# Seven block products for eight in six projection units, with block sums on GpSimd

### Which function is being tuned?

```python
def project(h, w_in):
    B, T, _ = h.shape
    p = h @ w_in                      # 1024 -> 3584 columns
    ...
    na_q, na_k, na_v, ret_q, ret_k, ret_v, ret_g, diff_q, diff_k, diff_v

def latent_layer(x, ...):
    h = x * (1 + scale1) + shift1
    ... = project(h, p['w_in'])
    na_o = na_latent(...)             # neighbourhood attention, with a masked bias
    ret_o, _, _ = retention_bidir(...)
    diff_o = diff_attn(...)
    y = merge_mixers(na_o, ret_o, ret_g, diff_o, p, lam_init)
    x = post_norm_residual(x, y, gate1, p['ln1_w'], p['ln1_b'])
    return channel_sublayer(x, shift2, scale2, gate2, p)
```

### Which lines change?

Six units are taken as couples (6, 7), (8, 9) and (10, 11). For each couple tile 0 is multiplied as before. Tiles 1 and 2, the two halves of the width and the two units make a 2x2 by 2x2 block product, which is formed from seven block products in place of eight (a Strassen-Winograd scheme). They run as four jobs, `quarter` 0 to 3, of two, two, two and one products of four matmuls. GpSimd forms four sums of the rows' blocks per layer and four sums of the weights' blocks per couple; VectorE adds the products from PSUM into `pn`. The sums take four ring places per layer.

```diff
+COUPLES = (6, 8, 10)
+QUARTER = 4
+    def couple(u):
+        return [("pN", u + 1, 0), ("pN", u, 0)] + [("quarter", u, n) for n in range(QUARTER)]
-    beside += [("pN", u, t) for u in (6, 7) for t in range(TILES)] + [("nkc", 0, None)]
+    beside += couple(6) + [("nkc", 0, None)]
-    beside += [("pN", u, t) for u in range(U_RET, U_RQ) for t in range(TILES)]
+    beside += [x for u in COUPLES[1:] for x in couple(u)]
...
-    loads += [("win", u) for u in range(IN_UNITS)] + early_units(l + 1)
+    for u in range(IN_UNITS):
+        if u == COUPLES[0]:
+            loads.append(("sums", 0))
+        if u in COUPLES:
+            loads.append(("sums", u))
+        loads.append(("win", u))
+    loads += early_units(l + 1)
...
+            def quarter(l, u, n, out):
+                def rows(k, t):
+                    return hT[:, 4 * k:4 * k + 4, t * P:(t + 1) * P]
+                s = row_sums(l)
+                sums_known(pe, l, u, (1, 1, 2, 3)[n])
+                parts = (((rows(0, 1), half_of(l, u, 0)), (s[:, 1], weight_sums(l, u, 1))),
+                         ((rows(1, 1), half_of(l, u, 1)), (s[:, 0], weight_sums(l, u, 0))),
+                         ((s[:, 2], weight_sums(l, u, 2)), (s[:, 3], half_of(l, u + 1, 1))),
+                         ((rows(1, 2), weight_sums(l, u, 3)),))[n]
+                for k, (left, right) in enumerate(parts):
+                    for c in range(CH // 2):
+                        mm = pe.matmul(out[:, UCOL * k:UCOL * (k + 1)], left[:, c, :], right[:, c, :],
+                                       start=(c == 0), stop=(c == CH // 2 - 1))
+                return mm
...
+                elif kind == "quarter":
...
+                    if where == 0:
+                        chain.link(dve.tensor_copy(c11, half(0, c11)))
+                        ins = dve.tensor_tensor(c21, half(1, c21), c11, ALU.add)
+                    elif where == 1:
+                        dve.tensor_tensor(c11, half(0, c11), c11, ALU.add)
...
+                        ins = dve.tensor_tensor(c12, half(1, c12), c21, ALU.add)
+                    elif where == 2:
+                        dve.tensor_tensor(c22, half(0, c22), c12, ALU.add)
+                        dve.tensor_tensor(c21, half(0, c21), c21, ALU.add)
+                        ins = dve.tensor_tensor(c12, half(1, c12), c12, ALU.add)
+                    else:
+                        ins = dve.tensor_tensor(c21, c21, half(0, c21), ALU.subtract)
...
+            def sums_of_rows(l):
...
+                pool.tensor_tensor(s[:, 0], a21, a22, ALU.add).then_inc(sums_ready.sem, 1)
...
+                pool.tensor_tensor(s[:, 3], a12, s[:, 1], ALU.subtract).then_inc(sums_ready.sem, 1)
+            def sums_of_weights(l, u, n):
...
+                elif n == 2:
+                    pool.wait_ge(job_ready.sem, job_ready.at(l, JOB_NO["pN", u + 1, 0] + 1))
+                    left, right = half_of(l, u + 1, 1), half_of(l, u + 1, 0)
+                else:
+                    pool.wait_ge(job_ready.sem, job_ready.at(l, JOB_NO["quarter", u, 0] + 1))
+                    left, right = weight_sums(l, u, 1), half_of(l, u, 1)
+                pool.tensor_tensor(out, left, right, ALU.subtract).then_inc(sums_ready.sem, 1)
...
                 wait_drained(pool, l, JOB_NO["xT", 2, 1])
+                sums_of_rows(l)
+                sums_of_weights(l, COUPLES[0], 0)
+                sums_of_weights(l, COUPLES[0], 1)
+                sums_of_weights(l, COUPLES[0], 2)
+                sums_of_weights(l, COUPLES[0], 3)
+                sums_of_weights(l, COUPLES[1], 0)
+                sums_of_weights(l, COUPLES[1], 1)
                 pool.wait_ge(rope_done.sem, rope_done.at(l, 1))
                 mask_bias(l)
...
+                sums_of_weights(l, COUPLES[1], 2)
+                sums_of_weights(l, COUPLES[1], 3)
+                for n in range(4):
+                    sums_of_weights(l, COUPLES[2], n)
```

More of the change, by code:

```diff
@@ L289, in front_order @@
             for x in beside[:each[u]]:
-                job(*x)
+                job(*x, *(("dve",) if x[0] == "quarter" else ()))
             beside = beside[each[u]:]
@@ L326, in unit_of_job, with units_of_job, jobs_of_pN @@
     return {"mod": ("mod", what, where), "pT": ("win", where), "pN": ("win", what)}.get(kind)
-LAST_JOB = {unit_of_job(j): j for j in range(len(JOBS)) if unit_of_job(j)}
+def units_of_job(j):
+    kind, u, _ = JOBS[j]
+    if kind == "quarter":
+        return [("win", u + 1), ("win", u), ("sums", u), ("sums", 0)]
+    return [unit_of_job(j)] if unit_of_job(j) else []
+LAST_JOB = {unit: j for j in range(len(JOBS)) for unit in units_of_job(j)}
+def jobs_of_pN(u, t):
+    first = u - u % 2
+    return JOB_NO["quarter", first, QUARTER - 1] if first in COUPLES and t else JOB_NO["pN", u, t]
 BIAS_STEP = 4
@@ L377, in releases_of @@
     gone = early_units(0) if l == 0 else []
-    last = {j: u for u, j in LAST_JOB.items()}
     wout = [("wout", u) for u in range(OUT_UNITS)]
@@ L383, in releases_of @@
                 gone.append(("arena", BIAS_PLACE))
-            if i in last:
-                gone.append(last[i])
+            gone += [u for u in units_of_job(i) if LAST_JOB[u] == i]
         elif kind == "early":
@@ L679, in build @@
         bias_masked = signal("bias_masked", 4)
-        lg_a, lg_b, lg_c = signal("decay_abs", 1), signal("decay_soft", 2), signal("decay_log", 1)
-        dec_exponent, tables_ready = signal("dec_exponent", 1), signal("tables_ready", 9)
+        decay_input, lg_b = signal("decay_input", 3), signal("decay_soft", 2)
+        tables_ready = signal("tables_ready", 9)
+        sums_ready = signal("sums_ready", 4 + 4 * len(COUPLES))
         kdec_scaled = signal("kdec_scaled", 1)
@@ L786, in wait_released @@
                 eng.wait_ge(early_ready.sem, early_ready.at(what[0], what[1] + 1))
-            elif kind in ("win", "mod"):
+            elif kind in ("win", "mod", "sums"):
                 eng.wait_ge(job_ready.sem, job_ready.at(l, LAST_JOB[unit] + 1))
@@ L830, in wait_drained, with row_sums, half_of, weight_sums @@
                     eng.wait_ge(done.sem, done.at(l, max(own)))
+        def row_sums(l):
+            return place_of(l, ("sums", 0)).rearrange("p (s c n) -> p s c n", s=4, c=CH // 2)
+        def half_of(l, u, k):
+            return place_of(l, ("win", u)).rearrange("p (k c n) -> p k c n", k=2, c=CH // 2)[:, k]
+        def weight_sums(l, u, n):
+            if n == 2:
+                return half_of(l, u + 1, 0)
+            return place_of(l, ("sums", u)).rearrange("p (k c n) -> p k c n", k=2, c=CH // 2)[:, 0 if n == 0 else 1]
+        def sums_known(eng, l, u, n):
+            eng.wait_ge(sums_ready.sem, sums_ready.at(l, 4 + 4 * COUPLES.index(u) + n + 1))
         def values_bank(u):
@@ L1100, in front_job @@
                     mm = mod_slice(BANK[j], l, what, where, place_of(l, name))
+                elif kind == "quarter":
+                    mm = quarter(l, what, where, out)
                 elif kind == "xT":
@@ L1130, in front_job @@
                     elif kind == "rkT":
-                        wait_drained(pe, l, *[JOB_NO["pN", u, t] for u in (8, 9) for t in range(TILES)])
+                        wait_drained(pe, l, *[jobs_of_pN(u, t) for u in (8, 9) for t in range(TILES)])
                         parts = [pn[:, i, C_RK + what * P:C_RK + (what + 1) * P] for i in range(TILES)]
@@ L1245, in values @@
                 elif u == N_DIFF:
-                    wait_drained(pe, l, *[JOB_NO["pN", i, j] for i in (6, 7) for j in range(TILES)])
+                    wait_drained(pe, l, *[jobs_of_pN(i, j) for i in (6, 7) for j in range(TILES)])
                 if kind == "na":
@@ L1754, in tables @@
                 if part == 0:
-                    act.wait_ge(lg_a.sem, lg_a.at(l, 1))
+                    act.wait_ge(decay_input.sem, decay_input.at(l, 1))
                     act.activation(lg[:, 1], lg[:, 0], ACT.Exp, scale=-1.0).then_inc(lg_b.sem, 1)
@@ L1759, in tables @@
                 elif part == 1:
-                    act.wait_ge(lg_c.sem, lg_c.at(l, 1))
+                    act.wait_ge(decay_input.sem, decay_input.at(l, 2))
                     for a, (qc, kcol) in enumerate(((K_IP1, K_127J), (K_128I, K_J))):
@@ L1770, in tables @@
                 elif part == 2:
-                    act.wait_ge(dec_exponent.sem, dec_exponent.at(l, 1))
+                    act.wait_ge(decay_input.sem, decay_input.at(l, 3))
                     act.activation(decay[:, :, :], decay[:, :, :], ACT.Exp).then_inc(tables_ready.sem, 1)
@@ L1843, in swish @@
             def swish(l):
-                wait_drained(act, l, *[JOB_NO["pN", u, t] for u in (SPLIT, U_RQ - 1) for t in range(TILES)])
+                wait_drained(act, l, *[jobs_of_pN(u, t) for u in (SPLIT, U_RQ - 1) for t in range(TILES)])
                 for t in range(TILES):
@@ L2004, in _, with drain_job @@
             dve.wait_ge(const_in.sem, 32)
-            def drain_job(l, j):
+            def drain_job(l, j, chain):
```

(56 more changed lines are left out.)

### Where does the old version spend its time?

The page is one execution under the profiler, slowest core; times in us unless marked ns, Lnnn a source line. Parts: engine busy times, 40 slices in busy tenths (PEclk is TensorE's granted clock), DMA queues, the critical chain, the costliest instruction groups (busy, mean ns, idle before and its releaser), DMA issues.

```text
span 1085.6 us, 16580 instructions
## 1 busy us (share of the span) xinstructions
PE 1033.9 (95%) x6604; PEld 685.8 (63%) x6605; DVE 428.1 (39%) x1034; ACT 233.2 (21%) x562; POOL 184.7 (17%) x190
## 2 busy tenths in 40 slices
PE   8999999999999999999989999999999999998885
PEld 2766877547866665555548577774787666655442
DVE  0034556225874221131164454542587622113117
ACT  0322325120021111111232332432001111111123
POOL 0122502005011111111111200200501111111112
PEclk9999999999989999999999999999999999999998
DMA  8995932698999999999989922226897999999984
GB/s 353 281 291 118 355 144 93 259 372 300 377 357 389 417 420 418 418 418 417 402 286 300 285 78 78 92 84 231 285 423 305 399 418 419 418 418 418 419 354 168
DMA packets 101682, 338.63 MB, mean 312 GB/s; under 512 B 20220, under 2 KB 61260, under 8 KB 69476
## 3 DMA queue, kind: packets, MB, share of 16 engines
q1 hardware_dynamic: 87456, 309.31, 74.0%
q0 software_dynamic: 13280, 25.08, 7.1%
q10 hardware_dynamic: 868, 3.15, 0.7%
HBM read 333.60 MB, written 28.25 MB: 333 GB/s over the span
## 4 chain that ended last, share of the span: by engine, by line
PE 76%; DMA 11%; SPq 7%; DVE 3%; ACT 1%; issue 1%; DVEq 0%; POOLq 0%; ACTq 0%
PE ps L1119 17%; PE ps L1446 14%; PE ps L1112 9%; SPq L959 7%; PE ps L1469 7%; PE ps L1308 5%; PE ps L1050 4%; PE ps L1300 3%; DMA tables<-in_exp_w_down 3%; DMA ring<-in_exp_w_up 3%; DMA arena<-in_exp_w_up 3%; PE ps L1415 2%; DMA ring<-in_w_mod 2%; PE ps L1407 2%; PE ps L1256 1%; PE ps L1232 1%
## 5 line engine op out<-in xcount | busy, mean ns | idle before, releaser
L1119 PE MATMUL ps<-ring,arena 128*128 128x256 f32 x864 | 194.0, 381 | 1.2 <-ACT arena L1788 1.2
L1446 PE MATMUL ps<-ring,arena 128*64 128x256 f32 x1264 | 182.0, 384 | 4.0 <-DMA ring<-in_exp_w_up 2.7
L1119 PEld LDWEIGHTS ps<-ring,arena 128*128 128x128 f32 x864 | 161.4, 190 | 25.3 <-issue 4.7
L1446 PEld LDWEIGHTS ps<-ring,arena 128*64 128x64 f32 x1264 | 111.8, 138 | 51.6 <-issue 7.8
L1112 PE MATMUL ps<-arena,ring 128*128 128x384 f32 x288 | 96.9, 490 | 0.2 <-ACT arena L1793 0.2
L1446 PE MATMUL ps<-arena 128*64 128x256 f32 x528 | 91.1, 381 | 0.1
L1469 PE MATMUL ps<-ring,arena 128*64 128x512 f32 x304 | 79.9, 596 | 4.5 <-DMA ring<-in_exp_w_down 3.6
L2430 DVE TENSOR_TENSOR arena<-arena,ps 128x256 f32<-128x256 f32 x32 | 13.5, 421 | 174.5 <-ACT arena L1863 174.5
L2736 POOL DMA_INDIRECT arena<-token_rows,arena x30 | 30.9, 1029 | 284.6 <-PE ps L1415 215.0
L1112 PEld LDWEIGHTS ps<-arena,ring 128*128 128x128 f32 x288 | 53.3, 190 | 36.1 <-issue 1.8
L2421 DVE COPY arena<-ps 128x512 f32<-128x512 f32 x32 | 22.1, 692 | 117.6 <-PE ps L1415 117.6
(11 more groups left out here) (327 smaller groups left out, 1473.6 us busy)
## 6 DMA issues: line engine op xcount, KB each, us to landing
ring<-in_w_mod SPq DMA_DIRECT2D x46, 1024.0 KB, 7.7
ring<-in_exp_w_gate SPq DMA_DIRECT2D x44, 1024.0 KB, 23.0
ring<-in_exp_w_down SPq DMA_DIRECT2D x39, 1024.0 KB, 23.0
ring<-in_exp_w_up SPq DMA_DIRECT2D x37, 1024.0 KB, 20.9
ring<-in_w_in SPq DMA_DIRECT2D x24, 1024.0 KB, 11.9
arena<-in_exp_w_up SPq DMA_DIRECT2D x19, 1024.0 KB, 23.0
arena<-in_exp_w_gate SPq DMA_DIRECT2D x14, 1024.0 KB, 20.7
arena<-in_exp_w_down SPq DMA_DIRECT2D x13, 1024.0 KB, 28.6
```

The lines of the kernel that those rows point to most:

```text
L1119: mm = pe.matmul(out[:, 0:w], hT[:, ch, where * P:(where + 1) * P], unit(l, name)[:, ch, 0:w], start=(ch == 0), stop=(ch == CH - 1))
L1446: mm = pe.matmul(ps[64 * w:64 * w + 64, i % 2, kind * FF:(kind + 1) * FF], xgT[:, ch, w * SLOTS:(w + 1) * SLOTS], weights[:, ch * FF:(ch + ...
```

### What were the times without the change?

| | |
|---|---|
| median of three runs | 1090.65 us (1088.41 to 1091.98) |
| the profiled execution: span | 1085.6 us |
| TensorE matmuls, busy | 1033.9 us (95%) |
| VectorE, busy | 428.1 us (39%) |
| ScalarE, busy | 233.2 us (21%) |
| GpSimd, busy | 184.7 us (17%) |
| chain that ended last | TensorE 76%, DMA 11%, SyncE's queue 7%, VectorE 3% |

### Faster or slower?

Slower: a run takes 2.0% more time than it did.

The kernel after took 1113.31 us (median of four runs; 1109.85 to 1114.58) against 1090.58 us before on the same chip: a ratio of 1.0205, 95% interval 1.0184 to 1.0227, so 2% slower. The profiled executions differ by as much: spans of 1107.7 and 1085.6 us.

A forecast was written before the change was run, and what follows sets the result against it. TensorE was taken to set the pace almost everywhere the change acts; 9.1 us saved, less 3.0 in the first couple and 1.5 for the late mask, gave about 4.6 us gained: 1086 us, range 1079 to 1094.

The forecast's parts named there:

- 24 matmuls fewer are worth 9.1 us of TensorE time: Three couples, two layers: four matmuls of 128x256 removed per couple, 24 at 381 ns, 9.1 us of TensorE time.
- the 4.6 us of the prediction's sum: Whole kernel: 9.1 us less 3.0 less 1.5, about 4.6 us gained.
- The other two couples (units 8 to 11, beside the neighbourhood heads) lie where TensorE is full and should give 6.1 us: The two couples after the first: TensorE full, busy 10.00 of 10 us at 150 to 160, giving 6.1 us.
- slack of VectorE: VectorE, busy 3.68 of 10 us at 150 to 160, takes some 2 us of drains per couple, mostly in idle time.
- GpSimd has the time for 34 us of sums per layer, so they cost nothing but the mask's delay: GpSimd, each layer: twelve weight sums at 2457 ns and four row sums of half that, 34 us; it has the time.
- The mask comes 22 us later, behind seven weight sums, and costs 1 to 2 us, at worst 8 us in each layer: GpSimd's four bias masking steps: 22 us later, wanted by neighbourhood heads just short of 140; 1 to 2 us, both layers.
- at worst 8 us in each layer: Strongest way to the slower side: late masking makes VectorE, then TensorE, stand 8 us in each layer, giving 1098 us.
- The first couple's saving (units 6 and 7, beside the differential heads) of 3.0 us is lost: First couple: its short quarter falls where TensorE already waits for VectorE and ScalarE; 8 of 24 matmuls, 3.0 us, mostly lost.
- VectorE's eight drains per couple fall into its idle time, and the four ring places cost nothing: Each couple: eight drains near 421 ns, mostly in idle time; sums hold four ring places, transfers have slack (DMA share 0.32).

### Why was the prediction wrong?

The main cause: GpSimd's sums hold VectorE. Most VectorE instructions from SBUF to SBUF that meet a sum stand until the GpSimd instruction under way has ended (a scaling of 0.62 us took 2.46 us), each weight sum is one instruction of 2.37 us, and it is issued beside heads whose softmax goes through such VectorE instructions. Sums that nobody uses, put beside the old eight products, cost 1.07% by themselves (1104.1 us). With the jobs of the change and sums that no matmul uses or waits for, the kernel took 1102.3 us; with one column of each sum, 1083.0 us. As ratios to the kernel before that is 1.0105 against 0.9905: holding costs 2.0%, about 22 us. The second cause is smaller: TensorE waits for late sums. With sums as late as in the change, made of one-column instructions that let VectorE through, the ratio was 0.9999, 0.94% or some 10 us above the one-column kernel.

The two costs overlap and must not be added. From ahead of the first sum to the wide jobs that end the projection, both layers together, the traced executions, one of each kernel, took 257.4 us with one column, 267.5 with late sums alone, 279.4 with VectorE held alone, and 280.1 with both, in the change itself: 10.1, 22.0 and 22.7 us more. While VectorE is held, lateness adds hardly anything there. That the two differences of ratios, 2.94%, come near the 3.0% between the change and the one-column kernel is partly chance: the kernels with values left out lack one pass over an expert's weights in layer 0, worth about 4 us (estimated from the time between the projections of the two layers), which the change has. Of the 11 us between the change and the kernel that does not use its sums, 0.7 us lie in those stretches and about 4 are that pass; the rest was not traced to a cause. Each ratio has an interval of about 0.3% to either side, so a difference of two is known to about 5 us. The moved mask is in both costs and was not run apart.

Step by step:

- *24 matmuls fewer are worth 9.1 us of TensorE time.* A little small: 381 ns is the mean of one of the two overlapping instructions of a matmul; a job of eight took 3.46 us, 0.43 us for each, so 24 are worth 10.4 us. With one column of each sum the kernel was 8.7 us faster than before (1083.0 against 1091.7 us on that chip; 0.95%, interval 0.58 to 1.33%), about 4 us of it by the missing expert pass; in the stretches up to the wide jobs it gained 4.2 us (261.6 to 257.4). That this is near the 4.6 us of the prediction's sum is partly luck, as what the mask cost there it cost by holding VectorE and not by being waited for.
- *The other two couples (units 8 to 11, beside the neighbourhood heads) lie where TensorE is full and should give 6.1 us.* This held only without the sums: with one column of each, the first couple's stretch of layer 0 was as long as before (31.3 against 31.2 us) and that of the other two 3.5 us shorter, the worth of its 8 matmuls; in layer 1 it was 0.7 us lost and 1.5 us gained. With VectorE held, seven products are no faster than eight: up to the wide jobs the sums took 277.1 us beside the old eight products and 279.4 us beside the seven. What was read as slack of VectorE, 3.68 us busy of 10, was the slack of a chain in which ScalarE, VectorE and TensorE follow one another; once its links are held up, that chain sets the pace and TensorE stands, 2.4 of 10 us in 180 to 190 us of layer 0, where it stood not at all before. (TensorE had not been quite full in 140 to 150 before, either: 9.59 of 10 us.)
- *GpSimd has the time for 34 us of sums per layer, so they cost nothing but the mask's delay.* This is the step that failed. The size was right (2457 ns was taken for a weight sum, 2365 measured), and GpSimd was idle; but idle time on GpSimd is not free while VectorE works in SBUF beside it: beside the old products, with their ring places and the later mask, the sums cost 12.4 us.
- *The mask comes 22 us later, behind seven weight sums, and costs 1 to 2 us, at worst 8 us in each layer.* Six weight sums stand ahead of it, and it ended 18.8 us later in layer 0 (144.07 against 125.28 us). Nobody waited for it: the first bias addition, at 148.62, followed its VectorE predecessor with no gap. What its delay did is another thing: the four mask instructions now hold VectorE too, inside the heads' stretch (in the kernel with one column per sum the 128x128 scaling still took 767 ns on average, against 352 before).
- *The first couple's saving (units 6 and 7, beside the differential heads) of 3.0 us is lost.* Too small: that stretch lost 9.8 us in layer 0 and 3.8 us in layer 1. GpSimd was not free early enough in layer 0: its loads of the bias tables and two stores stand ahead of the sums, which began only at 112 us, so the first quarter (the first two of the seven products) waited for the second weight sum until 122.4 us; TensorE, which had stood 2.1 us and then 1.7 us, went on at a mean granted clock of 0.66 in 120 to 130, and the first quarter took 6.20 us where a job of as many matmuls took 3.46 us, 2.7 us more. In layer 1 the first two weight sums were ready by 610.7 us, and the first quarter, at 661.7, waited for none.
- *VectorE's eight drains per couple fall into its idle time, and the four ring places cost nothing.* No loss by either shows, though neither was run apart: the drains took 0.41 to 0.42 us each, and the kernel with both and one column of each sum was the fastest of all, also up to the wide jobs.

The trace of the kernel before had the warning in it. Its mask ran from 116.67 to 125.28 us, and the same VectorE instruction took 0.62 us ahead of it and 2.14 us inside it:

```profile
111.44 0.62 DVE L2182 SCALAR_TENSOR_TENSOR arena<-arena,tables 128x384 f32<-128x384 f32 x1
...
121.40 2.14 DVE L2182 SCALAR_TENSOR_TENSOR arena<-arena,tables 128x384 f32<-128x384 f32 x1
```

The mean of a group hides this (809 ns over 16); the single instructions beside the busy neighbour show it.

The Trainium skill, page "SBUF — State Buffer", section "Who interferes with whom", states this: VectorE's second pair of SBUF ports is GpSimd's only one, it is an exclusive lock held for a whole instruction, and VectorE needs it in its two-port modes or for a second SBUF input. This trace agrees: the two-input scaling and the one-input instructions from SBUF to SBUF were held (2.46 and 1.00 us), the reduction from PSUM was not (0.94 us). No run here shows what lets the one-column instruction (0.20 us) through.

### What carries over to other kernels?

Before elementwise work goes to an idle GpSimd, look at what VectorE does at the same time: if it runs SBUF-to-SBUF instructions on the critical chain, each of them can stand for a whole GpSimd instruction, and VectorE's busy share will not show the slack that is lost. Look in the old trace for one VectorE instruction beside a GpSimd one and compare its time with the same instruction elsewhere. Cutting the GpSimd work into small pieces lets VectorE through but makes the work longer, and gained nothing here, where TensorE waited for it (1114.5 us). And where a trial kernel leaves values out, compare its counts of loads and instructions with the full one: here one pass over an expert's weights went with them.

### What did the runs show of the hardware?

- GpSimd's cost per instruction shows at small sizes: a subtraction took 2.37 us at 128x1024, 0.44 us at 128x128 in a row of 24 (eight of them 3.5 us), and about 0.15 to 0.16 us for one column in rows of 45.
- GpSimd's masking instructions hold VectorE as the sums do: the 128x128 scaling took 2.02 us inside one of them against 0.35 us alone.
- A VectorE instruction of 2 columns (a scaling, 0.17 us alone) took up to 1.2 us beside the sums: what it pays is the remainder of GpSimd's instruction, not its own size.
- TensorE's granted clock fell after it had stood 2.1 and then 1.7 us (a mean of 0.66 in 120 to 130), and after it had stood 9.2 us in the run with pieces (0.66 there too), where the first eight instructions then took 3.75 us against 1.89 us in the next quarter: the 1.2 GHz level against the 2.4 GHz one.
